# Pooling products on high and low parts, h's low parts multiplied last at the start of the MLP, edge columns in front of the rows

### Which function is being tuned?

```python
h = rms_norm(x, norm_mix_g)
d = mean_over_window(h) - h          # windows 2, 4, 8, 16: one for each group of 256 features
y = einsum('bsgc,gce->bsge', d, pool_w).reshape(B, S, D) * pool_scale
x = x + y
a = relu(einsum('bsd,df->bsf', rms_norm(x, norm_mlp_g), w_up))
x = x + einsum('bsf,fd->bsd', a * a, w_down)
return rms_norm(x, final_norm_g)
```

### What does the change do?

Pool weights and the pooling products' other operand are split into high and low parts, so each contraction is three products instead of one f32 product. ScalarE writes all high parts, VectorE the low parts of the operand, GpSimd the low parts of the pool weights and of the first MLP weight tile. The products of the first three MLP weight tiles are put in another order. The edge columns lie in front of the rows in DRAM and come with them; the pool weights are loaded ahead of the first MLP weights.

```diff
 def load_rows(i):
-    sp.dma_start(x_rows[:, i, 0:D], x_tiles[i]).then_inc(x_in[i], 16)
+    sp.dma_start(landed_rows[:, i, FRONT - FRONTS[i]:FRONT + D],
+                 x_tiles[i, :, FRONT - FRONTS[i]:FRONT + D]).then_inc(x_in[i], 16)

 load_rows(0)
-sp.dma_start(edges[:, :, :], edge_bands).then_inc(edges_in, 16)
 load_rows(1)
 load_rows(2)
 sp.dma_start(gain[:, :, :], gains).then_inc(gain_in, 16)
-load_pool_w(0)
-load_pool_w(1)
+for w in range(WINDOWS):
+    load_pool_w(w)
+load_w(0)
 load_turned(0)
-load_w(0)
-load_pool_w(2)
 load_turned(1)
-load_pool_w(3)
 load_turned(2)
...
 # ScalarE
+def split_pool_w(w):
+    act.wait_ge(pw_in[w], 16)
+    nc.scalar.copy(pw_hi[:, w, :, :], pw_raw[:, w, :, :]).then_inc(pw_hi_done, 1)
+def split_pooled(w):
+    for c in range(CT):
+        d = w * CT + c
+        act.wait_ge(banded, d + 1)
+        nc.scalar.activation(dt_hi[:, w, c, :], mixer_bank(d), ACT.Copy,
+                             scale=g_mix[:, d:d + 1]).then_inc(dt_hi_done, 1)
-for w in range(WINDOWS):
-    take_pooled(w)
+split_pool_w(0)
+split_pooled(0)
+split_pool_w(1)
+split_pooled(1)
+split_pool_w(2)
+split_pooled(2)
+split_pool_w(3)
+split_pooled(3)
 split_w(0)
 split_h2(0)
 split_h2(1)
 split_w(1)
...
 # VectorE
+def split_pooled(w):
+    for c in range(CT):
+        d = w * CT + c
+        dve.wait_ge(dt_hi_done, d + 1)
+        nc.vector.scalar_tensor_tensor(dt_lo[:, w, c, :], mixer_bank(d), g_mix[:, d:d + 1],
+                                       dt_hi[:, w, c, :].bitcast(f32),
+                                       ALU.mult, ALU.subtract).then_inc(dt_lo_done, 1)
 for w in range(WINDOWS):
-    take_pooled(w)
-add_pooled(0, [0])
-split_w(0)
-add_pooled(0, [1])
-split_h2(0)
-add_pooled(1)
-split_h2(1)
-add_pooled(2)
-split_h2(2)
-add_pooled(3)
-split_h2(3)
+    split_pooled(w)
+for w in range(WINDOWS):
+    add_pooled(w)
 split_w(1)
+for w in range(WINDOWS):
+    split_h2(w)
 split_w(2)
 # GpSimd
+for w in range(WINDOWS):
+    split_pool_w(w)
+pool.wait_ge(w_hi_done, 1)
+nc.gpsimd.tensor_tensor(w_lo[:, 0, :, :], w_raw[:, 0, :, :], w_hi[:, 0, :, :].bitcast(f32),
+                        ALU.subtract).then_inc(first_lo_done, 1)
 # TensorE, pool_out
+        hi, lo = pw_hi[:, w, c, cols], pw_lo[:, w, c, cols]
+        b_hi, b_lo = dt_hi[:, w, c, :], dt_lo[:, w, c, :]
+        nc.tensor.matmul(dst, hi, b_hi, start=(c == 0), stop=False)
+        nc.tensor.matmul(dst, hi, b_lo, start=False, stop=False)
+        last = nc.tensor.matmul(dst, lo, b_hi, start=False, stop=(c == CT - 1))
...
-for u, w in ((0, 0), (0, 1), (0, 2), (0, 3), (1, 0), (1, 1), (1, 2), (1, 3)):
-    pe.wait_ge(h2_lo_done, CT * (w + 1))
-    pe.wait_ge(*w_ready(u))
-    part(u, range(w * CT, (w + 1) * CT))
-for u in range(FIRST, UNITS):
+for u in range(FIRST):
+    for w in range(WINDOWS - 1):
+        first_part(u, w, "high by high")
+for w in range(WINDOWS - 1):
+    first_part(0, w, "low by high")
+first_part(0, WINDOWS - 1, "high by high")
+first_part(0, WINDOWS - 1, "low by high")
+first_part(1, WINDOWS - 1, "high by high")
+for w in range(WINDOWS):
+    first_part(1, w, "low by high")
+for w in range(WINDOWS):
+    for u in range(FIRST):
+        first_part(u, w, "high by low")
+pe.wait_ge(w_hi_done, FIRST + 1)
+for j in range(DT):
+    nc.tensor.matmul(unit_bank(FIRST), w_hi[:, FIRST, j, :], h2_hi[:, j, :], start=(j == 0), stop=False)
+    nc.tensor.matmul(unit_bank(FIRST), w_hi[:, FIRST, j, :], h2_lo[:, j, :], start=False, stop=False)
+pe.wait_ge(*w_ready(FIRST))
+for j in range(DT):
+    last = nc.tensor.matmul(unit_bank(FIRST), w_lo[:, FIRST, j, :], h2_hi[:, j, :], start=False,
+                            stop=(j == DT - 1))
...
+for u in range(FIRST + 1, UNITS):
```

More of the change, by code:

```diff
@@ L46 @@
 EDGES = 4
+FRONT = WINDOWS * (EDGES - 1) * EDGE
+FRONTS = (WINDOWS * EDGE, FRONT, 0)
 UPS = FT
@@ L73, with build @@
 SHIFT_SCALE = 2
-def build(nc, x_tiles, x_turned, edge_bands, gains, pool_w, weights, ident_in, out):
+def build(nc, x_tiles, x_turned, gains, pool_w, weights, ident_in, out):
     f32 = mybir.dt.float32
@@ L94, in build @@
             inner = room("inner", [P, WINDOWS, OUT])
-            edges = room("edges", [P, WINDOWS, EDGES * EDGE])
             last_band = room("last_band", [P, WINDOWS, T - 2 * OUT])
@@ L98, in build @@
             pw_raw = room("pw_raw", [P, WINDOWS, CT, WC])
-            dt = room("dt", [P, WINDOWS, CT, T])
+            pw_hi = room("pw_hi", [P, WINDOWS, CT, WC], f32r)
+            pw_lo = room("pw_lo", [P, WINDOWS, CT, WC], f32r)
+            dt_hi = room("dt_hi", [P, WINDOWS, CT, T], f32r)
             first_band = room("first_band", [P, WINDOWS, OUT])
@@ L104, in build @@
             own_row = room("own_row", [P, OUT])
+            dt_lo = room("dt_lo", [P, WINDOWS, CT, T], f32r)
         a_hi = sb("a_hi", [P, FT, T], f32r)
@@ L109, in build @@
         with ExitStack() as rooms:
-            x_rows = rooms.enter_context(nc.sbuf_tensor("x_rows", [P, TILES, D + 1], f32))
+            landed_rows = rooms.enter_context(nc.sbuf_tensor("landed_rows", [P, TILES, FRONT + D + 1], f32))
         y_gained = sb("y_gained", [P, DT, T])
-        after_x_rows = sb("after_x_rows", [P, TILES * (D + 1) - DT * T])
+        after_x_rows = sb("after_x_rows", [P, TILES * (FRONT + D + 1) - DT * T])
         with ExitStack() as rooms:
@@ L147, in build @@
         ps = ctx.enter_context(nc.psum_tensor("ps", [P, 8, 512], f32))
+        x_rows = landed_rows[:, :, FRONT:]
+        first_edges = landed_rows[:, 0, FRONT - FRONTS[0]:FRONT].rearrange("p (w c) -> p w c", w=WINDOWS)
+        last_edges = landed_rows[:, 1, 0:FRONT].rearrange("p (w c) -> p w c", w=WINDOWS)
         g_mix, scale, g_mlp, g_fin = (gain[:, i, :] for i in range(4))
@@ L196, in build @@
         x_in = [sem(f"x_in{i}") for i in range(TILES)]
-        edges_in = sem("edges_in")
         pw_in = [sem(f"pw_in{w}") for w in range(WINDOWS)]
@@ L216, in build @@
         banded = sem("banded")
-        dt_act = sem("dt_act")
-        dt_dve = sem("dt_dve")
+        pw_hi_done = sem("pw_hi_done")
+        pw_lo_done = [sem(f"pw_lo_done{w}") for w in range(WINDOWS)]
+        dt_hi_done = sem("dt_hi_done")
+        dt_lo_done = sem("dt_lo_done")
         pooled = sem("pooled")
@@ L223, in build @@
         w_hi_done = sem("w_hi_done")
+        first_lo_done = sem("first_lo_done")
         w_lo_done = sem("w_lo_done")
@@ L247, in w_ready @@
         def w_ready(u):
-            return w_lo_done, u + 1
+            return (first_lo_done, 1) if u == 0 else (w_lo_done, u)
         def store_piece(engine, k):
@@ L414, in split_w, with split_pool_w @@
                                         w_hi[:, u % SPLIT, :, :].bitcast(f32), ALU.subtract).then_inc(w_lo_done, 1)
+            def split_pool_w(w):
+                dve.wait_ge(pw_hi_done, w + 1)
+                nc.vector.tensor_tensor(pw_lo[:, w, :, :], pw_raw[:, w, :, :], pw_hi[:, w, :, :].bitcast(f32),
+                                        ALU.subtract).then_inc(pw_lo_done[w], 1)
             def square_rows(i):
@@ L435, in scale_band, with add_pooled @@
                                         ALU.mult).then_inc(half_scaled_dve, 1)
[L437 to L443, removed]
+            def split_pooled(w):
[5 more added lines that the diff above has]
+                                                   ALU.mult, ALU.subtract).then_inc(dt_lo_done, 1)
+            def add_pooled(w):
                 dve.wait_ge(xt_in[w], 16)
-                for d in (w * CT + e for e in es):
+                for d in range(w * CT, (w + 1) * CT):
                     dve.wait_ge(pooled, d + 1)
@@ L517, in _ @@
                 if i == 0:
-                    dve.wait_ge(edges_in, 16)
-                    nc.vector.tensor_copy(first_band[:, :, 0:EDGE], edges[:, :, 0:EDGE]).then_inc(first_band_done, 1)
+                    nc.vector.tensor_copy(first_band[:, :, 0:EDGE], first_edges).then_inc(first_band_done, 1)
                 scale_band(i)
@@ L579, in root, with split_pool_w @@
                                         ALU.pow).then_inc(rs_x_done, 1)
+            def split_pool_w(w):
+                pool.wait_ge(pw_hi_done, w + 1)
+                nc.gpsimd.tensor_tensor(pw_lo[:, w, :, :], pw_raw[:, w, :, :], pw_hi[:, w, :, :].bitcast(f32),
+                                        ALU.subtract).then_inc(pw_lo_done[w], 1)
             nc.gpsimd.iota(shift[:, :], [[-SHIFT_SCALE, OUT]], base=1 - SHIFT_SCALE * HALO,
@@ L587, in _ @@
             pool.wait_ge(inner_done, 1)
-            pool.wait_ge(edges_in, 16)
             nc.gpsimd.tensor_copy(last_band[:, :, 0:END - EDGE],
                                   inner[:, :, 0:END - EDGE]).then_inc(last_band_made, 1)
-            nc.gpsimd.tensor_copy(last_band[:, :, END - EDGE:END + EDGE],
-                                  edges[:, :, EDGE:3 * EDGE]).then_inc(last_band_made, 1)
             nc.gpsimd.tensor_copy(last_band[:, :, END + EDGE:END + PARTS[1] - EDGE],
```

(46 more changed lines are left out.)

### What did one profiled run look like?

How to read it: one execution, slowest core, us unless ns; L and a number is a source line. 1 busy time by engine, 2 the same in 40 slices (tenths; PEclk the granted TensorE clock), 3 DMA queues, 4 the chain that set the end, 5 groups by cost and what they waited for, 6 DMA issues and landing times.

```text
span 277.1 us, 4060 instructions; the slowest of 8 cores (273.9 to 277.1 us)
## 1 busy us (share of the span) xinstructions
PE 267.7 (97%) x1666; PEld 263.7 (95%) x1666; DVE 134.5 (49%) x201; ACT 124.4 (45%) x202; POOL 4.6 (2%) x15
## 2 busy tenths in 40 slices
PE   8599999999999999999999999999999999999992
PEld 8587999999999999999999999999999999999992
DVE  5369745237578664554455433334343434343214
ACT  3356575435666765566556533234343434343110
POOL 2100000000000000000000000000000000000002
PEclk9989888888888888888888888899999999999996
DMA  6996364433443344334433443344444444400005
GB/s 188 297 330 232 131 250 151 153 114 115 151 141 112 128 154 147 109 125 151 151 106 126 151 150 124 110 150 151 151 154 151 151 155 151 153 1 0 2 0 189
DMA packets 11970, 39.20 MB, mean 141 GB/s; under 512 B 1456, under 2 KB 1712, under 8 KB 11952
## 3 DMA queue, kind: packets, MB, share of 16 engines
q1 hardware_dynamic: 11664, 38.43, 42.1%
q10 hardware_dynamic: 288, 0.52, 0.5%
HBM read 37.63 MB, written 1.31 MB: 141 GB/s over the span
## 4 chain that ended last, share of the span: by engine, by line
PE 93%; DMA 3%; DVE 1%; issue 1%; ACT 0%; SPq 0%; DVEq 0%; POOL 0%
PE ps L620 29%; PE ps L618 29%; PE ps L619 29%; PE ps L631 3%; DMA x_rows<-x_tiles 3%; PE ps L647 2%; DVE result L570 0%; ACT junk L315 0%; PE ps L682 0%; DVEq L82 0%; PE ps L675 0%; POOL rs_x L578 0%; PE ps L680 0%; SPq L278 0%; PE ps L689 0%
## 5 line engine op out<-in xcount | busy, mean ns | idle before, releaser
L413 DVE TENSOR_TENSOR w_lo<-w_raw,w_hi 128x1024 fp32r<-128x1024 f32 x64 | 78.1, 1225 | 113.9 <-ACT w_hi L309 113.9
L309 ACT CAST w_hi<-w_raw 128x1024 fp32r<-128x1024 f32 x64 | 66.9, 1046 | 107.9 <-PE ps L620 107.9
L618 PE MATMUL ps<-h_hi,w_hi 128*128 128x320 f32 x256 | 86.2, 337 | 0.0
L619 PE MATMUL ps<-h_lo,w_hi 128*128 128x320 f32 x256 | 85.7, 335 | 0.0
L620 PE MATMUL ps<-h_hi,w_lo 128*128 128x320 f32 x256 | 85.7, 335 | 0.0
L619 PE MATMUL ps<-a_lo,w_hi 128*128 128x320 f32 x256 | 80.8, 315 | 0.0
L618 PE MATMUL ps<-a_hi,w_hi 128*128 128x320 f32 x256 | 80.8, 315 | 0.0
L620 PE MATMUL ps<-a_hi,w_lo 128*128 128x320 f32 x256 | 80.7, 315 | 0.0
L618 PEld LDWEIGHTS ps<-h_hi,w_hi 128*128 128x128 f32 x256 | 55.9, 218 | 0.2
L619 PEld LDWEIGHTS ps<-h_lo,w_hi 128*128 128x128 f32 x256 | 55.9, 218 | 0.2
L620 PEld LDWEIGHTS ps<-h_hi,w_lo 128*128 128x128 f32 x256 | 55.9, 218 | 0.0
(11 more groups left out here) (65 smaller groups left out, 96.0 us busy)
## 6 DMA issues: line engine op xcount, KB each, us to landing
w_raw<-weights SPq DMA_DIRECT2D x64, 512.0 KB, 3.3
x_rows<-x_tiles SPq DMA_DIRECT2D x3, 512.0 KB, 8.1
xt<-x_turned SPq DMA_DIRECT2D x4, 320.0 KB, 10.8
pw_raw<-pool_w SPq DMA_DIRECT2D x4, 256.0 KB, 9.1
out<-result SPq DMA_DIRECT2D x3, 256.0 KB, 2.3
out<-result ACTq DMA_DIRECT2D x2, 256.0 KB, 2.2
edges<-edge_bands SPq DMA_DIRECT2D x1, 64.0 KB, 3.6
ident<-ident_in SPq DMA_DIRECT2D x1, 64.0 KB, 14.3
```

The costliest lines, as they stand in the source:

```text
L309: nc.scalar.copy(w_hi[:, u % SPLIT, :, :], w_raw[:, u % RAW, :, :]).then_inc(w_hi_done, 1)
L413: nc.vector.tensor_tensor(w_lo[:, u % SPLIT, :, :], w_raw[:, u % RAW, :, :], w_hi[:, u % SPLIT, :, :].bitcast(f32), ALU.subtract).then_inc ...
L618: nc.tensor.matmul(dst, hi, b_hi, start=(opens and j == 0), stop=False)
L619: nc.tensor.matmul(dst, hi, b_lo, start=False, stop=False)
```

### What were the times without the change?

| | us |
|---|---|
| runs | 278.38 and 291.8, median 285.09 |
| the profiled execution, and its span | 278.9, 277.1 |
| spans of the cores | 273.9 to 277.1 |
| TensorE busy | 267.7 (97%) |
| VectorE busy | 134.5 (49%) |
| ScalarE busy | 124.4 (45%) |
| GpSimd busy | 4.6 (2%) |
| mean granted TensorE clock, by core | 0.876 to 0.884 |

### Did it help?

Faster: a run takes 0.74% less time than it did.

The changed kernel took 276.11 us (median of 35 executions, 275.43 to 286.17), the kernel before 277.99 us (34, 276.62 to 291.8) on the same chip. The ratio is 0.9926, with a 95% interval of 0.9906 to 0.9947: faster by 0.74%, about 2 us, where 0.9 us was forecast. The ratio is taken from the fast executions alone, in which both dies took equally long, so it is not exactly the quotient of the two medians.

The account below looks back on a forecast made before the run. TensorE was taken to bound the kernel, never waiting from 26 us on, so only the first 26 us were open. From 278.9 us, 0.4 for the rows and 0.5 for pooling and MLP gave about 278.0 us, range 275.0 to 281.0.

Parts of the forecast that it names:

- rows 0.4 us earlier: TensorE's 2.96 us wait for the second row tile: one transfer issue of about 0.45 us goes, 0.4 us gained.
- Pooling and the first MLP products, 0.5 us: Pooling saves 1.3 to 2.8 us of TensorE time, but the MLP waits for other engines; 0.5 us counted.
- the third pair of high parts of h: Before the MLP: ScalarE's weight cast stands in front of this pair, so it comes near 26.5 us.
- low parts asked for last would be ready: First MLP products: low parts of h are asked for last, when they are ready; no separate size given.
- The rival: Waits of some 2 us between pooling and MLP lower TensorE's clock, GpSimd's pool-weight splits come late: 281.5 us.
- the step that nothing changes behind the first 26 us: From 26 us on TensorE never waits; matmuls start 0.164 us apart and their number stays.

### Why was the prediction right in its direction and half in its size?

Forecast: 278.0 us, a gain of 0.9 us, 0.4 of it from earlier rows and 0.5 from pooling and the first MLP products. Measured: 276.11 against 277.99 us, ratio 0.9926 (0.9906 to 0.9947). The time lay within the range of 275.0 to 281.0 us and the direction was right; the gain was about double. That the time itself was only 1.9 us off says little: the forecast was counted from one execution of 278.9 us, whereas the median before is 277.99 us, so that 278.0 is also what no change at all would have given, and the range held that too.

**The main cause.** The kernel is 0.74% faster because the slowest core gets to its long, unchanged part sooner. It reaches the fourth MLP weight tile at 39.68 us instead of 43.17 in the two traces, and from there to the end both kernels take the same 234.2 us. Two things are in that: the stretch from the band products to the fourth weight tile is 25.21 instead of 25.92 us on the mean core, and the latest of eight cores ends its band products at 14.79 instead of 17.33 us. That is more than the medians differ, as the traced execution of the kernel before was 0.9 us slower than its median and that of the kernel after 0.5 us faster. How the measured median divides can be worked out, but was not isolated on that chip: an execution takes some 1.9 us longer than its slowest core's span, so that span fell from 276.1 to 274.2 us; the median core's span fell from 274.15 to 273.45 in the traces. That leaves 0.7 us for every core and 1.2 us for a slowest core that stands closer to the rest.

**The term that was mis-sized: rows 0.4 us earlier.** I priced the vanished transfer by its issue, 0.45 us, as if every core gained it. The median core gained almost nothing (second tile taken up at 7.62 instead of 7.71 us; the first tile, now longer, is even taken up 0.5 us later on the mean core). What went is the late core, and by the division above that was worth some 1.2 us to the slowest core. In the two traces the latest core's band products end 2.5 us sooner: its rows came 1.2 us sooner, and the last two tiles' products took 4.07 instead of 5.44 us, since TensorE was no longer granted 0.50 behind a wait of 2.96 us. I had read that low clock in the trace before, but only as a danger for the MLP; the gain from its going away here I put at nothing. In each of four traces with the edge columns in a transfer of their own between the first and second row tile, one core of eight took up its second tile at 9.56 to 10.06 us; in six traces with the edges in front of the rows the latest was at 8.56 to 8.98. By the end of the band products the latest core stood at 17.33 to 18.92 us in the four and at 14.75 to 16.40 us in the six. I read one core's row, the slowest of eight, and didn't ask how the others stood: a page of the slowest core shows the cost of being last. With the edges in front alone, on a chip at a higher clock, the median core stayed at 259.2 us and the slowest core stood 1.1 us over it instead of 1.7 (medians of 12 and 25 executions); the ratio, 0.9975 (0.9941 to 1.001), does not by itself exclude no gain. With everything but the edges that distance was 1.0 us in 12 executions, although its trace had a core at 10.06 us, and on cores 4 to 7 of another chip the slowest core stood at 259.1 us with the edges in front alone and at 259.0 us before. I can't explain that. So that late cores went is shown by the traces, but the late core's share of the time isn't settled.

**Pooling and the first MLP products, 0.5 us: right, a little low.** I said that pooling would be done early and TensorE then wait for the third pair of high parts of h, some 2 us in all. From its start to the first MLP matmul pooling took 7.07 instead of 8.74 us, and the wait was 0.60 us on the slowest core (0.5 to 1.8 on the others), and 0.7 us were left. I had counted the 48 products at 0.164 us each, or at 0.133 (6.4 us in all) if the full clock were used in proportion; at a granted clock of 1.00 they came 0.147 us apart, between the two. That low parts asked for last would be ready was right. Taking them window by window again, with the split pooling kept, made TensorE wait 1.9 to 3.3 us for them and the kernel 3.9 us slower than before (272.11 against 268.24 us). With pooling in f32 and the rest as changed, the products were back at 9.20 us, and from the band products to the fourth weight tile it took about 1 us more than with split products (25.66 against 24.61 us). So on that chip the split products brought the shorter stretch, and only together with the new order.

**The rival: it did not come on the first chip, in other forms it did elsewhere.** I feared that waits ahead of the MLP lower TensorE's clock, and that GpSimd is late. GpSimd's pool-weight splits took 1.35 us each, and on no core did TensorE wait for them. The wait ahead of the MLP, 0.5 to 1.8 us in one piece, was followed by no granted clock under 0.81 on any core. With h's low parts taken window by window it was: TensorE waited 0.8 us three times on one core, and 0.50 was granted behind it, on six of eight cores. On the first chip the granted clock stood at 0.81 from 20 to 25 us on, depending on the core, to about 180 us in both kernels, and the shorter head was kept in full. On a chip where the clock returns to 1.00 early, the whole change saved 1.3 us up to the fourth weight tile and gave 1.2 back behind it (220.19 instead of 218.97 us), in a second stretch at 0.81 that the kernel before lacks. There the ratio was 0.9975 (0.9942 to 1.0008): cores 4 to 7 were 1.15 us faster and cores 0 to 3 0.55 us slower (median spans), and the slowest core counts. So the step that nothing changes behind the first 26 us held on the first chip and failed on this one. The kernel with everything but the edges gave back 1.0 us, the one with the edges alone 0.1, so on this chip it goes with the split pooling and the new order. On other chips, cores of kernels with neither had further stretches at 0.81 as well. Why the clock falls a second time stays open.

### What carries over to other kernels?

Where the time is that of the slowest of several cores, look at every core ahead of the first common bottleneck: what helps the median core by nothing can still take a late core away. A wait can cost more than its length: here 2.96 us of waiting were followed by band products that took 1.4 us longer at a granted clock of 0.50. If a product gets shorter, check first which engine feeds what comes behind it; here VectorE's sums and low parts needed another order before TensorE could use a part of the 1.7 us. A gain of half a per cent ahead of a clock-limited stretch should be looked for on more than one chip.

### What did the runs show of the hardware?

The time of the same kernel before was 277.99, 268.24, 262.85 and 262.62 us on the four chips, and the granted clock goes with it: about 0.88, 0.93 or 0.94 on the second chip's cores 0 to 3, and 0.98 on the other two. In the kernel before, the stretches at 0.81 last to about 180 us on the first chip and to 35 to 39 us on the third, with TensorE busy in both; 0.81 is neither of the engine's two levels of 1.2 and 2.4 GHz. The Trainium skill ("TensorE: Matmul & The Clock Gate", section "Seeing it yourself") names a peak-current limit that takes a die to 13/16 of the clock and holds it while the load lasts. The level agrees (0.81), the holding doesn't: on the third chip the clock was back at 1.00 with TensorE at 82 matmuls in 12 us.

Nor does the whole die move as one: in the trace of everything but the edges there, core 0 was at 0.81 in 42 to 54 us, while core 2 of the same die was at 1.00; cores went in pairs (0 and 1, 2 and 3). In one execution of the changed kernel on the first chip cores 0, 1, 4 and 5 had spans of 255.7 to 258.0 us, the other four 272.8 to 274.2.

These products of a 128x128 weight tile and 320 columns came 0.266 us apart at a granted clock of 0.50 (with the old MLP order, behind its waits), 0.164 at 0.81 and 0.147 at 1.00. From 0.50 to 0.81 that is in proportion to the clock, from 0.81 to 1.00 it is only 10%; what else paces them at 1.00 wasn't tried.

GpSimd took 2.42 us for the low part of a 128x1024 weight tile, VectorE 1.22 us for another of that size. The Trainium skill ("GPSIMD Engine Reference", section "Engine selection") states about a factor of two for such two-input operations, and the trace agrees.
